# Tokens of a mixture-of-experts layer brought to their slots by one-hot products on TensorE, and another order of full and light experts

## What was changed

The scatter to `x_rows`, the reads back from it and the clearing of `x_rows` are gone. For each next expert VectorE makes a one-hot matrix (token by slot) and TensorE multiplies it with the tokens into banks 6 and 7 of PSUM, from where VectorE transposes as before. The key of each place (`key_at`), which tells the slot of each token, is worked out in `choose_light` by four more operations. The order of places goes from `NLNNNNLL` to `NLNLNNNL`.

```diff
-        x_rows = nc.dram_tensor("x_rows", (NO_ROW + P, D), F32, kind="Internal").ap()
-        ROW_STEPS, ROWS_KNOWN = 42, 30
+        ROW_STEPS, ROWS_KNOWN, KEYS_KNOWN = 44, 34, 11
...
-        KINDS = "NLNNNNLL"
+        KINDS = "NLNLNNNL"
...
+        TOKEN_BANKS = (6, 7)
+
+        def packed(e):
+
+            return light(e) and light(e - 1)
...
             link(pool.memset(zero_rows[:], 0.0))
-            pool.dma_start(x_rows[SLOT_TOKENS:SLOT_TOKENS + 5 * P, :].rearrange("(n p) d -> p n d", p=P),
-                           zero_rows[:].unsqueeze(1).broadcast_to([P, 5, D])).then_inc(y_stored, 16)
-            pool.dma_start(x_rows[SLOT_TOKENS + 5 * P:NO_ROW, :], zero_rows[0:32]).then_inc(y_stored, 16)
...
-            pool.wait_ge(xn_ready, TT + LRU_NORMED + 3)
             with pool.Fori(0, n_pass) as p:
 
                 pool.wait_ge(rows_ready, p * ROW_STEPS + ROWS_KNOWN)
                 pool.sem_inc(pool_link, 1)
-                for c in range(2):
-                    for t in range(TT):
-                        pool.indirect_dma_start(x_rows[:], bass.IndirectOffsetOnAxis(row_of[:, c, t:t + 1], 0),
-                                                xn_moe[:, t], None).then_inc(x_moved, 16)
-                        pool.wait_ge(x_moved, p * 64 + 16 * (c * TT + t + 1))
-                        pool.sem_inc(pool_link, 1)
-
                 pool.wait_ge(freed, p * ALL_LEFT + ONCE_GONE)
                 pool.sem_inc(pool_link, 1)
                 for e in range(E - 1):
-                    pool.wait_ge(xg_v, p * E + (e + 1))
-                    pool.sem_inc(pool_link, 1)
-                    n_rows = LIGHT_TOKENS if light(e + 1) else SLOT_TOKENS
-                    row = RANK_AT[e + 1] * SLOT_TOKENS
-                    pool.dma_start(x_slots[0:n_rows], x_rows[row:row + n_rows, :]).then_inc(x_landed, 16)
                     pool.wait_ge(y_ready_m, p * 2 * E + 2 * (e + 1))
...
+            def token_rows(p, e):
+
+                pe.wait_ge(onehot_ready, p * ONE_HOTS + 2 * (e + 1))
+                if e == 1:
+                    pe.wait_ge(xn_ready, TT + LRU_NORMED + 3)
+                if packed(e):
+                    outs = [(QUARTERS[2 * h + b], TOKEN_BANKS[0], b, h) for h in range(2) for b in range(LIGHT_BLOCKS)]
+                    rounds = [outs]
+                else:
+                    rounds = [[(QUARTERS[b], TOKEN_BANKS[h], b, h) for b in range(LIGHT_BLOCKS if light(e) else BLOCKS)]
+                              for h in range(2)]
+                for outs in rounds:
+                    for t in range(TT):
+                        for rows_q, bank, b, h in outs:
+                            mm = tile(rows_q, bank, slice(0, BANK), onehot[:, t, QUARTERS[b]],
+                                      xn_moe[:, t, h * BANK:(h + 1) * BANK], start=t == 0, stop=t == TT - 1)
+                mm.then_inc(tokens_ps, 1)
...
# TensorE, normal expert: before the gate product of step 3
+                        if (m, w) == (3, 0):
+                            token_rows(p, e + 1)
# TensorE, light expert: behind the second down product
+                if e < E - 1:
+                    token_rows(p, e + 1)
...
+            def one_hot_of(p, e):
+
+                dve.wait_ge(rows_ready, p * ROW_STEPS + KEYS_KNOWN)
                 for t in range(TT):
-                    dve.tensor_scalar(onehot[:, t], slot_no[:], rs[:, 6, t:t + 1], None,
+                    dve.tensor_scalar(onehot[:, t], slot_no[:], key_at[:, t, e:e + 1], None,
                                       ALU.is_equal).then_inc(onehot_ready, 1)
...
-            def transpose_tokens_of(p, e, to_xg, blocks=BLOCKS):
-
-                dve.wait_ge(x_landed, p * 16 * (E - 1) + e * 16)
-                return [dve.transpose(to_xg[QUARTERS[to], :, QUARTERS[b]],
-                                      x_slots[QUARTERS[b]].rearrange("p (a b) -> p a b", b=P)[:, :, QUARTERS[to]])
-                        for to in range(4) for b in range(blocks)][-1]
+            def transpose_tokens_of(p, e):
+
+                to_xg = gathered[e % 2]
+                dve.wait_ge(tokens_ps, p * (E - 1) + e)
...
+                rows_of = psum[:, TOKEN_BANKS[0]:TOKEN_BANKS[1] + 1].rearrange("p h (a b) -> p (h a) b", b=P)
+                for to in range(4):
+                    for b in range(LIGHT_BLOCKS if light(e) else BLOCKS):
+                        ins = dve.transpose(to_xg[QUARTERS[to], :, QUARTERS[b]], rows_of[QUARTERS[b], :, QUARTERS[to]])
+                return ins
...
# VectorE, choose_light: four more operations, the key of each place
+                for t in range(TT):
+                    then(dve.tensor_tensor(heavier, at_place, key[:, t].unsqueeze(1).broadcast_to([P, E, E]), ALU.mult), p)
+                    then(dve.tensor_reduce(key_at[:, t], heavier, AX, ALU.add), p)
```

More of the change, by code:

```diff
@@ L142, in trunk @@
             key = sb(s, "key", [P, TT, E], F32)
+            key_at = sb(s, "key_at", [P, TT, E], F32)
             last_gate = sb(s, "last_gate", [P, TT], F32)
@@ L161, in trunk @@
         NO_ROW = E * SLOT_TOKENS
-        x_rows = nc.dram_tensor("x_rows", (NO_ROW + P, D), F32, kind="Internal").ap()
         y_rows = nc.dram_tensor("y_rows", (NO_ROW + P, D), F32, kind="Internal").ap()
-        ROW_STEPS, ROWS_KNOWN = 42, 30
+        ROW_STEPS, ROWS_KNOWN, KEYS_KNOWN = 44, 34, 11
         picked = raw_more[:, 1:3].rearrange("p a (b d) -> p (a b) d", d=D)
-        x_slots = picked[0:SLOT_TOKENS, 0]
         totals, is_last, capacity, rank_of, later_by = (plan[:, n] for n in range(5))
@@ L362, in trunk @@
         main_ps = sem("main_ps")
-        x_moved = sem("x_moved")
-        x_landed = sem("x_landed")
+        tokens_ps = sem("tokens_ps")
         main_ready = sem("main_ready")
@@ L686, in trunk @@
         FLUSHES = flushed_before(E)
+        ROWS_CLEARED = 32
+        ONE_HOTS = 2 * E
         MAIN_PS, MAIN_DONE, SIDE_DONE = 5 * NORMALS + FLUSHES, 6 * NORMALS, 2 * FLUSHES + 1
@@ L691, in stored_before @@
         def stored_before(e):
-            return 64 + sum(STORED_EACH[:e])
+            return ROWS_CLEARED + sum(STORED_EACH[:e])
         def ring(n):
@@ L925, in _ @@
             pool.wait_ge(xn_ready, TT)
-            pool.wait_ge(y_stored, 64)
+            pool.wait_ge(y_stored, ROWS_CLEARED)
             gain(gain_lru[:, 0:D], norm_mix[1])
@@ L1936, in gather @@
             def gather(p):
-                pe.wait_ge(onehot_ready, p * 4 + 2)
+                pe.wait_ge(onehot_ready, p * ONE_HOTS + 2)
                 for a in range(KT):
@@ L2812, in xg_copy @@
                             [P, 4, SLOT_TOKENS]), ALU.mult).then_inc((xg_half, xg_v)[h], 1)
-            def transpose_tokens_of(p, e, to_xg, blocks=BLOCKS):
-                dve.wait_ge(x_landed, p * 16 * (E - 1) + e * 16)
-                return [dve.transpose(to_xg[QUARTERS[to], :, QUARTERS[b]],
-                                      x_slots[QUARTERS[b]].rearrange("p (a b) -> p a b", b=P)[:, :, QUARTERS[to]])
-                        for to in range(4) for b in range(blocks)][-1]
+            def transpose_tokens_of(p, e):
+                to_xg = gathered[e % 2]
+                dve.wait_ge(tokens_ps, p * (E - 1) + e)
+                if packed(e):
+                    for to in range(4):
+                        for h in range(2):
+                            for b in range(LIGHT_BLOCKS):
+                                ins = dve.transpose(to_xg[QUARTERS[to], 4 * h:4 * h + 4, QUARTERS[b]],
+                                                    psum[QUARTERS[2 * h + b], TOKEN_BANKS[0]].rearrange(
+                                                        "p (a b) -> p a b", b=P)[:, :, QUARTERS[to]])
+                    return ins
+                rows_of = psum[:, TOKEN_BANKS[0]:TOKEN_BANKS[1] + 1].rearrange("p h (a b) -> p (h a) b", b=P)
+                for to in range(4):
+                    for b in range(LIGHT_BLOCKS if light(e) else BLOCKS):
+                        ins = dve.transpose(to_xg[QUARTERS[to], :, QUARTERS[b]], rows_of[QUARTERS[b], :, QUARTERS[to]])
+                return ins
             def silu(n, m):
@@ L2854, in transpose_onehot @@
             def transpose_onehot(p):
-                dve.wait_ge(onehot_ready, p * 4 + 4)
+                dve.wait_ge(onehot_ready, p * ONE_HOTS + 2 * E)
                 for t_from in range(4):
@@ L2881, in choose_light @@
                                        rank_at[:].unsqueeze(2).broadcast_to([P, E, E]), ALU.is_equal), p)
-                then(dve.tensor_tensor(at_place, at_place, number[:].unsqueeze(1).broadcast_to([P, E, E]), ALU.mult), p)
-                then(dve.tensor_reduce(experts_by_place, at_place, AX, ALU.add), p)
+                then(dve.tensor_tensor(heavier, at_place, number[:].unsqueeze(1).broadcast_to([P, E, E]), ALU.mult), p)
+                then(dve.tensor_reduce(experts_by_place, heavier, AX, ALU.add), p)
+                for t in range(TT):
```

(10 more changed lines are left out.)

## The program it belongs to

```python
def swiglu(h, w_gate, w_up, w_down):
    return (jax.nn.silu(h @ w_gate) * (h @ w_up)) @ w_down

def moe_swiglu(h, w_router, w_gate, w_up, w_down):     # T = 256, 8 experts, TOP_K = 2
    logits = (xt @ w_router).astype(jnp.float32)
    top_val, top_idx = lax.top_k(logits, TOP_K)
    gates = jax.nn.softmax(top_val, axis=-1)
    ...
    buf = jnp.zeros((P, D), h.dtype).at[dest].set(xt[tok_sorted])
    ...
    out = lax.map(expert_block, (buf.reshape(n_blocks, MOE_BLOCK, D), block_expert)).reshape(P, D)
    contrib = out[dest] * gate_sorted[:, None].astype(out.dtype)
    y = jnp.zeros((T, D), h.dtype).at[tok_sorted].add(contrib)
```

## The kernel as it stood

| | |
|---|---|
| median of 3 runs | 1272.79 us |
| profiled execution, its own time | 1273.44 us |
| its span | 1271.3 us |
| PE busy | 1206.1 us (95%) |
| DVE busy | 607.7 us (48%) |
| ACT busy | 272.6 us (21%) |
| POOL busy | 89.2 us (7%) |
| DMA moved | 442.37 MB, mean 348 GB/s |
| queue q1 (weights and other hardware queues' loads) | 424.96 MB, 82.9% of 16 engines |
| queue q0 (software, issued by GpSimd) | 15.98 MB, 3.5% |

### Its profile

The page is one execution under the profiler, slowest core; times in us unless marked ns, Lnnn a source line. Parts: engine busy times, 40 slices in busy tenths (PEclk is TensorE's granted clock), DMA queues, the critical chain, the costliest instruction groups (busy, mean ns, idle before and its releaser), DMA issues.

```text
span 1271.3 us, 23559 instructions
## 1 busy us (share of the span) xinstructions
PE 1206.1 (95%) x9746; PEld 619.6 (49%) x9746; DVE 607.7 (48%) x1374; ACT 272.6 (21%) x416; POOL 89.2 (7%) x131
## 2 busy tenths in 40 slices
PE   9999999999999999998899999999999999786777
PEld 5778888888897533333233333333333333121112
DVE  5988656565787353444133533423353352141433
ACT  4864433334695100000000010001001001000001
POOL 3402111111001000000000000000000000001000
PEclk9999999999999999999999999999999999989999
DMA  8727655556449998999999999999999999999995
GB/s 312 272 103 274 245 198 198 198 180 186 146 181 408 368 385 343 425 410 426 416 425 424 427 427 410 427 425 411 426 425 419 420 425 427 413 427 425 426 426 211
DMA packets 88023, 442.37 MB, mean 348 GB/s; under 512 B 7394, under 2 KB 18484, under 8 KB 44660
## 3 DMA queue, kind: packets, MB, share of 16 engines
q1 hardware_dynamic: 83232, 424.96, 82.9%
q0 software_dynamic: 4624, 15.98, 3.5%
q10 hardware_dynamic: 68, 0.02, 0.0%
HBM read 430.45 MB, written 10.09 MB: 347 GB/s over the span
## 4 chain that ended last, share of the span: by engine, by line
PE 75%; DMA 18%; DVE 2%; SPq 2%; ACT 1%; issue 1%; POOL 0%; DVEq 0%; ACTq 0%
PE psum L1927 46%; DMA raw_more<-in_moe_up_wide 9%; PE psum L475 8%; PE psum L476 8%; PE psum L477 8%; DMA raw<-in_moe_w_down 2%; DMA raw_more<-in_moe_gate_wide 2%; DMA raw_more<-in_moe_w_down 2%; DMA raw<-in_moe_up_last 2%; SPq L819 2%; PE psum L1432 1%; DMA gain_out<-in_norm_final 1%; PE psum L1933 1%; DVE w_lo L452 0%; PE psum L1578 0%
## 5 line engine op out<-in xcount | busy, mean ns | idle before, releaser
L1927 PE MATMUL psum<-raw_more,hT 128*32 128x512 f32 x1496 | 373.6, 593 | 10.2 <-DMA raw_more<-in_moe_w_down 10.2
L1927 PE MATMUL psum<-raw,hT 128*32 128x512 f32 x856 | 231.5, 593 | 5.9 <-DMA raw<-in_moe_w_down 5.8
L1927 PE MATMUL psum<-raw_more,xg 128*32 128x512 f32 x1592 | 224.0, 601 | 6.6 <-DMA raw_more<-in_moe_up_wide 5.0
L1927 PE MATMUL psum<-raw_more,xg_odd 128*32 128x512 f32 x1360 | 194.3, 593 | 12.8 <-DMA raw_more<-in_moe_up_wide 6.6
L1927 PE MATMUL psum<-raw,xg_odd 128*32 128x512 f32 x880 | 130.6, 593 | 15.3 <-DMA raw_more<-in_moe_up_last 7.0
L1927 PEld LDWEIGHTS psum<-raw_more,xg 128*32 128x32 f32 x1592 | 65.6, 111 | 139.2 <-issue 133.2
L1927 PE MATMUL psum<-raw,xg 128*32 128x512 f32 x848 | 127.5, 600 | 5.5 <-DMA raw_more<-in_moe_up_last 3.1
L2848 DVE STREAM_TRANSPOSE hT<-hid 32x128 f32<-32x128 f32 x420 | 126.8, 302 | 6.5
L1927 PEld LDWEIGHTS psum<-raw_more,hT 128*32 128x32 f32 x1496 | 87.8, 109 | 78.5 <-issue 59.4
L452 DVE TENSOR_TENSOR w_lo<-raw,w_hi 128x2048 fp32r<-128x2048 f32 (+1 forms) x50 | 112.5, 2267 | 26.4 <-ACT w_hi L446 26.4
L1927 PEld LDWEIGHTS psum<-raw_more,xg_odd 128*32 128x32 f32 x1360 | 54.2, 110 | 124.2 <-issue 101.0
(11 more groups left out here) (413 smaller groups left out, 1448.0 us busy)
## 6 DMA issues: line engine op xcount, KB each, us to landing
raw_more<-in_moe_w_down SPq DMA_DIRECT2D x71, 1024.0 KB, 26.1
raw_more<-in_moe_up_wide SPq DMA_DIRECT2D x61, 1024.0 KB, 26.2
raw_more<-in_moe_gate_wide SPq DMA_DIRECT2D x59, 1024.0 KB, 26.4
raw<-in_moe_w_down SPq DMA_DIRECT2D x41, 1024.0 KB, 27.0
raw<-in_moe_gate_wide SPq DMA_DIRECT2D x37, 1024.0 KB, 25.6
raw<-in_moe_up_wide SPq DMA_DIRECT2D x34, 1024.0 KB, 26.5
raw<-in_ffn_w_gate SPq DMA_DIRECT2D x14, 1024.0 KB, 5.3
raw<-in_ffn_w_up SPq DMA_DIRECT2D x14, 1024.0 KB, 6.0
```

The source lines that it names most:

```text
L1927: return pe.matmul(psum[rows_q, bank, cols], stationary, moving, start=start, stop=stop, tile_position=(0, rows_q.start), skip_group_check ...
```

## Timing with the edit

The edit saved 0.66% of the run time.

The kernel after the change took 1264.87 us (median of 4 runs, 1264.56 to 1265.74) against 1272.69 us (1272.55 to 1273.93): 7.8 us less. The ratio is 0.9934, with a 95% interval of [0.9922, 0.9946].

A forecast was written before the change was run, and what follows sets the result against it. The prediction took DMA as the bound, 827 us against 781 us of TensorE with the products. Its terms, 5.5 + 3 + 1 - 1 = 8.5 us less, gave 1264.3 us, range 1258.5 to 1269.0.

The forecast's parts named there:

- That the DMA sets the end: Over the eight experts, weight loading needs 827 us of DMA against 757 us of TensorE, so DMA sets the end.
- The bytes of the reads, 5.5 us: In the DMA-bound stage, removing seven reads of 2.4 MB in all saves 5.5 us at 426 GB/s.
- The further cost of the reads, 3 us: Windows with a read and a store fall to 405 GB/s, about 1 us each; half given to reads, 3 us.
- The scatters worth only 1 us: In the first expert the ring is full, so time freed by four scatters is mostly waited away; 1 us gained.
- The price of the products in the first expert, 1 us: The early part of 24 us of one-hot products on TensorE delays releases in the first expert, costing 1 us.
- That the three normal experts in a row fit: TensorE falls 24 us behind over three normal experts; the last light one gives back about 30 us: close, but fits.
- the rival that the prediction named: Behind three normal experts the ring runs full; two DMA idle stretches of 6 us end at 1276 us; slower given 0.06.
- The order of the places: NLNLNNNL puts three normal experts before the last light one; no term of its own in the forecast sum.

## Afterwards

### Why the prediction was right, and which of its terms were not

The prediction was 1264.3 us and the measurement 1264.87 us (1272.69 before). The mechanism held: a stage in which the DMA engines set the pace lost transfers. That the total came out within 0.6 us is luck, as three misses cancelled: the reads had cost about 13 us and not 8.5, while the products in the first expert cost 2.5 us and not 1, and a wait of 2.4 us near the end had not been counted.

**The main cause.** The kernel is faster because the seven reads of tokens from DRAM are gone, six of them from a stage where the weight loads keep the DMA engines full. With reads of the same shapes put back into the new kernel, into a buffer that nobody uses, it took 1275.44 us where the kernel before took 1273.16 on the same chip (ratio 1.0018 against 0.9934 without the reads): 0.84%, 10.7 us, more than the whole gain.

**That the DMA sets the end: right.** The prediction added up 827 us of DMA against 757 us of TensorE for the eight experts. In both traces nearly all windows of 20 us from 540 us to the last load have a DMA share of 1.01, and the last weights land 13.0 us before the end in both.

**The bytes of the reads, 5.5 us: nearly right.** The first of the seven falls into the first expert, where loads wait for TensorE; the other six have 2.1 MB, 4.9 us at 426 GB/s.

**The further cost of the reads, 3 us: the term that was mis-sized.** Windows of 20 us that hold a store of results and a read moved 403 to 407 GB/s; the prediction took each dip for about 1 us and gave half of it to the read and half to the store. But the store costs nothing but its bytes: windows with a store alone moved 424 to 427 GB/s. With a read too, 0.79 MB of weights stayed out for a read of 0.39 MB. So the six dips, 5.9 us, were all the reads'. And the prediction had nothing for the end of the stream: in its last 12 us the DMA engines were busy to 0.55 with the reads and to 0.76 without, 2.4 us of difference. Together with the bytes, six reads had cost about 13 us, some 2.1 us each. A second way leads to the same: from 540 us on the new kernel needed 10.5 us less although its DMA also waited about 2.4 us for TensorE, near 1140 us. With the reads put back that wait was gone (the window from 1140 to 1160 us moved 426 GB/s and not 383), which is why they cost 10.7 us and not 13.

What the end of the stream owes to the reads isn't parted from another cause. Each of the four kernels traced with reads of the old shape ended at a share of 0.52 to 0.60, and each of the three without any at 0.76 to 0.83. But in those three the DMA had also waited for TensorE shortly before, 2.4 us or more, and engines that were behind can have caught up there. With the reads over 128 partitions it ended at 0.63, between the two.

About half of the reads' cost was their shape. With the same bytes spread over 128 partitions in rows of 3 or 2 KB, and not over 96 or 64 in rows of 4 KB, the reads cost 5.7 us and not 10.7, and one such read kept back 0.45 MB.

The Trainium skill's page "SBUF — State Buffer", section "Door 1: The DMA port swizzle", states that partitions 0 to 63 all lie on the same 8 of 16 DMA ports. By that rule a read of 96 rows puts 8 rows on each of these ports and 4 on the others, and one of 64 rows puts 8 on half the ports; an estimate from it is 128 x 4 KB / 426 GB/s = 1.23 us for either. The traces agree with it in direction, and are above it in size (1.9 us for the read of 96 rows), so uneven ports alone, reckoned like this, don't explain all of it. Nor did a store of the same 96 rows, spread over the partitions in the same way, lower its window (427 GB/s). The measured figures decide.

**The scatters worth only 1 us: right, against what two windows suggest.** The four scatters of tokens to DRAM fell into two windows of 20 us that moved 344 and 354 GB/s instead of 426, which looks like 7 us. Taken away alone, they gave no difference clear of noise: 1272.49 us against 1273.16 (ratio 0.9994 [0.9985, 1.0004]). The ring of weight buffers is full there, and the first expert's matmuls release it too slowly. No load was issued from 469.7 to 480.4 us with the scatters or without, and the windows without them moved 294 and 341.

**The price of the products in the first expert, 1 us: too low.** The one-hot products of the next expert's tokens take TensorE 3.4 us. The new kernel stood 2.5 us behind at 540 us although the scatters were gone, and with the products done twice it lost 3.3 us more there. With the ring full, 3.4 us of TensorE is about 3.4 us of the DMA.

**That the three normal experts in a row fit: only just.** Sums of 781 us for TensorE with the products against 827 us for the DMA don't decide this; how far TensorE falls behind in one stretch does. In the new kernel the DMA waited about 2.4 us near 1140 us, in the third of the three, which is the beginning of the rival that the prediction named (12 us of idle DMA); the prediction's sum had nothing for it. With the products done twice the kernel took 1277.27 us, 12.4 us more, 3.3 of them in the first expert and 8.6 in the second and third of the three normal ones.

**The order of the places.** The prediction gave the new order no gain of its own, and it has none: the kernel before with nothing but the new order took 1272.89 us against 1273.16. But with the products and the old order, four normal experts in a row, the kernel took 1268.66 us against 1273.16 (ratio 0.9963 against 0.9934), so the new order is worth 3.7 us there. It doesn't save time; it keeps the products from costing it.

So the account is: reads 13 us less, products in the first expert 2.5 us more, DMA waiting near 1140 us 2.4 us more; 8.1 us less, against 7.8 us measured.

### What to carry to other kernels

Where a stream of weights keeps the DMA full, price a small transfer in it by what the stream loses in that window (here 0.79 MB for 0.39 MB), not by its own bytes, and try it over 128 partitions if it has to stay (here 5.7 us and not 10.7 for seven). A dip in GB/s is a loss only if the buffers were free: look whether loads were being issued at all, for here two windows at 350 GB/s cost nothing. When work moves to an engine with room on average, put it where that engine isn't behind: the same 3.4 us of TensorE cost 3.3 us with a full ring, while of 24 us more over all experts only 12.4 showed in the time, 11.9 of them in the stretches with a full ring.

### What the hardware showed that was not expected

- A read from DRAM into 96 partitions, 0.39 MB beside a full stream, lowered the total to between 270 and 361 GB/s for about 3.5 us at a DMA share of 1.01; the same bytes over 128 partitions left the window at 424 GB/s. A store of 0.39 MB from 96 partitions, also by GpSimd's queue, left it at 427.
- Where the read comes from made no difference: a window with a read from the input `x` moved 407 GB/s, and the same window with a read from `x_rows` 404.
- The last 12 us of the weights' stream ran at a DMA share of 0.52 to 0.60 in every kernel with the 96- and 64-row reads, 0.63 with those over 128 partitions, and 0.76 to 0.83 without reads.
- What makes the packets slower, the spread over partitions, the length of the rows or the number of packets (112 and 80), wasn't parted.
